# First norm: factor and modulation scale in one step, sums of squares by one addition and four products, first two projection tiles taken chunk by chunk

**Trace summary.** How to read it: one execution, slowest core, us unless ns; L and a number is a source line. 1 busy time by engine, 2 the same in 40 slices (tenths; PEclk the granted TensorE clock), 3 DMA queues, 4 the chain that set the end, 5 groups by cost and what they waited for, 6 DMA issues and landing times. The chain is left out here.

```text
span 2562.1 us, 27941 instructions
## 1 busy us (share of the span) xinstructions
PE 2291.0 (89%) x7615; PEld 1133.8 (44%) x7616; DVE 895.5 (35%) x2161; ACT 595.1 (23%) x1054; POOL 287.0 (11%) x460
## 2 busy tenths in 40 slices
PE   4698999999796898899999939999999999999993
PEld 1243555444453444455545414444444444444441
DVE  4546553026552333455466541211111111111211
ACT  3500011235541222334333211111111111111111
POOL 0001020100001000000002121111111111111111
PEclk8899999999897888799999959999999999999997
DMA  9224131422446344122246244675558788687962
GB/s 378 87 109 123 51 66 50 158 98 94 136 162 219 147 146 147 41 79 77 76 134 228 97 165 141 211 264 180 170 191 323 268 324 324 219 323 267 314 209 59
DMA packets 106526, 438.92 MB, mean 171 GB/s; under 512 B 14956, under 2 KB 53580, under 8 KB 85884
## 3 DMA queue, kind: packets, MB, share of 16 engines
q1 hardware_dynamic: 76160, 309.46, 32.4%
q0 software_dynamic: 26160, 113.16, 16.2%
q10 hardware_dynamic: 4112, 15.14, 1.5%
HBM read 356.39 MB, written 83.10 MB: 172 GB/s over the span
## 5 line engine op out<-in xcount | busy, mean ns | idle before, releaser
L2403 PE MATMUL bank<-arena 128*128 128x512 f32 x1120 | 492.4, 596 | 14.5 <-issue 14.5
L2098 PE MATMUL bank<-arena 128*128 128x512 f32 (+1 forms) x960 | 359.4, 534 | 19.5 <-ACTq L1003 19.5
L2403 PEld LDWEIGHTS bank<-arena 128*128 128x128 f32 x1120 | 212.4, 190 | 290.5 <-issue 290.5
L2319 PE MATMUL bank<-arena 128*128 128x512 f32 (+1 forms) x544 | 262.9, 619 | 0.2 <-DMA arena<-mix_d 0.2
L2098 PEld LDWEIGHTS bank<-arena 128*128 128x128 f32 x960 | 168.6, 192 | 206.4 <-issue 185.2
L2431 PE MATMUL bank<-arena 128*128 128x512 f32 x560 | 250.3, 600 | 10.0 <-issue 10.0
L1988 DVE COPY arena<-bank 128x512 f32<-128x512 f32 x50 | 34.6, 693 | 550.0 <-PE bank L2418 550.0
L2431 PEld LDWEIGHTS bank<-arena 128*128 128x128 f32 x560 | 103.7, 190 | 133.8 <-issue 130.7
L2319 PEld LDWEIGHTS bank<-arena 128*128 128x128 f32 (+1 forms) x544 | 97.1, 193 | 92.1 <-issue 91.1
L2250 PE MATMUL bank<-arena 128*128 128x64 f32 x568 | 95.9, 302 | 35.2 <-ACTq L1160 21.9
L1998 DVE TENSOR_TENSOR arena<-bank,arena 128x512 f32<-128x512 f32 (+1 forms) x50 | 34.5, 690 | 255.8 <-PE bank L2431 209.3
(11 more groups left out here) (461 smaller groups left out, 2697.4 us busy)
## 6 DMA issues: line engine op xcount, KB each, us to landing
arena<-wg SPq DMA_DIRECT2D x32, 2048.0 KB
arena<-wu SPq DMA_DIRECT2D x32, 2048.0 KB, 15.1
arena<-wd SPq DMA_DIRECT2D x32, 2048.0 KB, 8.2
arena<-mod_w SPq DMA_DIRECT2D x12, 2048.0 KB, 13.0
z_d<-arena ACTq DMA_DIRECT2D x12, 1056.0 KB, 6.4
arena<-z_d POOLq DMA_DIRECT2D x10, 1056.0 KB, 7.5
arena<-kc POOLq DMA_DIRECT2D x8, 1280.0 KB, 6.0
arena<-vc POOLq DMA_DIRECT2D x8, 1280.0 KB, 5.6
```

The costliest lines, as they stand in the source:

```text
L2098: ins = mm(bank[n % 2][:, 0:w], wz[:, i % 3, k, :], hT[:, k, t0:t0 + w], start=(k == 0), stop=(k == KT - 1))
L2319: ins = mm(bank[5 + q][0:r], l, wo[:, k, 512 * q:512 * q + 512], start=(k == 0), stop=(k == KT - 1))
L2403: ins = mm(bank[bk][:, :], xgT[:, s, k, :], m[w][:, k, :], start=(k == 0), stop=(k == KT - 1))
```

**Old kernel.**

| what | before |
|---|---|
| median of 3 runs | 2570.75 us |
| the profiled execution: its own time, its span | 2563.86 us, 2562.1 us |
| PE busy in the span | 2291.0 us (89%) |
| DVE, ACT, POOL busy | 895.5, 595.1, 287.0 us |
| mean granted TensorE clock | 0.939 |
| PE, busy tenths in slices 1 to 8 of 40 (64 us each) | 4 6 9 8 9 9 9 9 |
| DVE, the same slices | 4 5 4 6 5 5 3 0 |

**Computes.**

```python
mod = silu(c) @ mod_w + mod_b                 # c: 1 prompt row, 8 sample rows; mod_w: 1024 x 6144
sh1, sc1, g1, sh2, sc2, g2 = split(mod, 6)
h = (x * rsqrt(mean(x * x) + EPS) * norm_mix) * (1.0 + sc1) + sh1
z = h @ w_in                                  # 1024 x 2304: xa, ga, gb, gc, xb, uc, q, k, v
# four head groups (RG-LRU, gated conv, S5, windowed attention), out projection, gate g1,
# then a second norm with sh2, sc2, an MoE of 32 experts with top 2, and gate g2
```

**Patch.**

- Sums of squares: in place of one reduction over 8 blocks and one product with ones, VectorE adds blocks 4 to 7 to blocks 0 to 3, and TensorE does four products with ones that accumulate. The buffer of squares is now free after the products (`norm1_mm`), no longer after the sum.
- `scaled` multiplies each block by the modulation scale and the factor in one operation (eight of 512 columns); only chunk 4 keeps the old form. ScalarE's part of the modulation now adds the shift alone (scale 1.0), and so does VectorE's.
- Tiles 0 and 1 of the projection go chunk by chunk: (tile 0, chunk 0), (tile 1, chunk 0), (tile 0, chunk 1), and so on. Step `modp` 0, `s5par` and `modp` 1 now follow one another, after both tiles.
- The order of the work on ScalarE, VectorE and TensorE in the norm, and of the loads, is changed to match. `ZN` numbers the chunks of `z` in their new order.

```diff
--- before.py
+++ after.py
@@ -312,7 +312,7 @@
         def tile(i):
             return ([("qkv", i)] if i < NT else []) + ([("qkn", i - 1)] if 1 <= i <= NT else []) + ([("qkt", i - 2)] if i >= 2 else [])
 
-        SCHEDULE = [("mod",), ("norm1",), *zc(0), ("modp", 0), ("s5par",), *zc(1), ("modp", 1), *zc(2), ("modp", 2), ("s5tab", 0), *zc(3),
+        SCHEDULE = [("mod",), ("norm1",), *(("z", i, c) for c in range(5) for i in range(2)), ("modp", 0), ("s5par",), ("modp", 1), *zc(2), ("modp", 2), ("s5tab", 0), *zc(3),
                     ("s5prep", 0), ("modp", 3), *zc(4, 0, 1), ("s5a", 0, 0), *zc(4, 2), ("s5a", 0, 1), *zc(4, 3), ("s5a", 0, 2),
                     *zc(4, 4), *zc(5, 0), ("s5a", 0, 3), *zc(5, 1, 2), ("s5b", 0), *zc(5, 3, 4), *zc(6, 0), ("s5c", 0), ("s5tab", 1),
                     *zc(6, 1, 2, 3, 4), *zc(7, 0), ("s5prep", 1), *zc(7, 1, 2, 3), ("s5a", 1, 0), *zc(7, 4), *zc(8, 0), ("s5a", 1, 1),
@@ -394,6 +394,7 @@
 
         def batch(b):
             return range(4 * b, min(4 * b + 4, NT))
+        ZN = {s[1:]: n for n, s in enumerate(s for s in SCHEDULE if s[0] == "z")}
         TILES = {"A": 10, "s5prep": 4, "s5a": 4, "s5b": 5, "s5c": 8, "outA": 5, "outB": 5, "outC": 5, "glu": 10, "qkt": 1, "tab": 7}
         base = ring_plan(SCHEDULE, TILES)
         RB = 4
@@ -499,10 +500,10 @@
                 weights(3)
                 part(1)
                 first(0)
+                first(1)
                 part(2)
                 part(3)
                 part(4)
-                first(1)
                 first(2)
                 sp.dma_start(s5p[:, 0:3, :], A["s5p"]).then_inc(S("ld_s5"), 16)
                 sp.dma_start(s5b, A["s5b"]).then_inc(S("ld_s5"), 16)
@@ -532,7 +533,7 @@
 
             def z(step, i, c):
                 if c == 0 and 1 <= i <= 9:
-                    sp.wait_ge(S("z_mm"), 5 * i)
+                    sp.wait_ge(S("z_mm"), ZN[i - 1, 4] + 1)
                     sp.dma_start(wz[:, (i + 2) % 3], A["w_z"][i + 2]).then_inc(S(f"ld_wz{(i + 2) % 3}"), 16)
 
             def wq(step):
@@ -772,7 +773,7 @@
                 pool.dma_start(buf[0][:, 0:T], ztile(GB, 1)).then_inc(S("ld_gb"), 16)
 
             def s5prep(step, j):
-                pool.wait_ge(S("norm1_ss"), 5)
+                pool.wait_ge(S("norm1_mm"), 5)
                 link(pool.memset(toep, 0.0))
                 pool.wait_ge(S("s5_kern"), j + 1)
                 kern = buf[0][0:16, 1024:1024 + GH * P].rearrange("p (g m) -> p g m", g=GH)
@@ -980,7 +981,7 @@
                     t0, w = CHUNKS[c]
                     act.wait_ge(S(f"ld_x{c}"), 16)
                     if c:
-                        act.wait_ge(S("norm1_ss"), c)
+                        act.wait_ge(S("norm1_mm"), c)
                     link(act.activation(sqb[:, :, 0:w], hT[:, :, t0:t0 + w], ACT.Square))
                     act.sem_inc(S("norm1_sq"), 1)
 
@@ -999,26 +1000,31 @@
                     act.wait_ge(S("norm1_x"), c + 1)
                     for k in range(AFK):
                         link(act.activation(hT[:, k, t0:t0 + w], hT[:, k, t0:t0 + w], ACT.Identity,
-                                            bias=modT[:, k, 0:1], scale=sc1[:, k, 0:1]))
+                                            bias=modT[:, k, 0:1], scale=1.0))
                     act.sem_inc(S("h_ready"), 1)
                 squares(0)
                 rstd(0)
                 squares(1)
+                rstd(1)
                 affine(0)
                 squares(2)
-                rstd(1, 2)
+                evacuate(0, 0)
+                affine(1)
+                evacuate(1, 0)
+                rstd(2)
                 squares(3)
-                affine(1)
-                evacuate(0, 0)
+                evacuate(0, 1)
+                affine(2)
+                evacuate(1, 1)
+                rstd(3)
                 squares(4)
-                rstd(3, 4)
-                affine(2)
-                evacuate(0, 1)
+                evacuate(0, 2)
+                rstd(4)
                 affine(3)
-                evacuate(0, 2)
+                evacuate(1, 2)
 
             def z(step, i, c):
-                if i or c >= 3:
+                if i >= 2 or c >= 3:
                     evacuate(i, c)
 
             def evacuate(i, c):
@@ -1026,7 +1032,7 @@
                 t0, w = CHUNKS[c]
                 if c == 0 and i >= 2:
                     act.wait_ge(S(f"z_stored{i % 2}"), 16 * (i // 2))
-                n = 5 * i + c
+                n = ZN[i, c]
                 act.wait_ge(S("z_mm"), n + 1)
                 if sl == UC:
                     o = zst[:, i % 2].rearrange("p (s n) -> p n s", s=CL)[:, t0 // CL:(t0 + w) // CL, :]
@@ -1435,39 +1441,44 @@
                     dve.wait_ge(S("norm1_sq"), c + 1)
                     if c >= 2:
                         dve.wait_ge(S("norm1_mm"), c - 1)
-                    link(dve.tensor_reduce(ssum[:, c % 2, 0:w], sqb[:, :, 0:w].rearrange("p k t -> p t k"), AX.X, ALU.add))
+                    link(TT(sqb[:, 0:4, 0:w], sqb[:, 0:4, 0:w], sqb[:, 4:8, 0:w], ALU.add))
                     dve.sem_inc(S("norm1_ss"), 1)
 
                 def scaled(c):
                     t0, w = CHUNKS[c]
                     dve.wait_ge(S("norm1_rstd"), c + 1)
-                    x = hT[:, :, t0:t0 + w]
-                    link(TT(x, x, rst1[:, t0:t0 + w].unsqueeze(1).broadcast_to([P, KT, w]), ALU.mult))
+                    if c == 4:
+                        x = hT[:, :, t0:t0 + w]
+                        link(TT(x, x, rst1[:, t0:t0 + w].unsqueeze(1).broadcast_to([P, KT, w]), ALU.mult))
+                    else:
+                        for k in range(KT):
+                            x = hT[:, k, t0:t0 + w]
+                            link(STT(x, x, sc1[:, k, 0:1], rst1[:, t0:t0 + w], ALU.mult, ALU.mult))
                     dve.sem_inc(S("norm1_x"), 1)
 
-                def affine(c):
+                def shifted(c):
                     t0, w = CHUNKS[c]
                     for k in range(AFK, KT):
-                        link(TS(hT[:, k, t0:t0 + w], hT[:, k, t0:t0 + w], sc1[:, k, 0:1], modT[:, k, 0:1], ALU.mult, ALU.add))
+                        link(TS(hT[:, k, t0:t0 + w], hT[:, k, t0:t0 + w], modT[:, k, 0:1], None, ALU.add))
                     dve.sem_inc(S("hd_ready"), 1)
                 dve.wait_ge(S("ld_vec"), 16 * 2)
                 sums(0)
                 mod_rows(0)
-                scaled(0)
+                sums(1)
                 mod_rows(1)
                 mod_cols(0)
                 mod_cols(1)
-                sums(1)
-                affine(0)
+                scaled(0)
+                shifted(0)
                 sums(2)
                 scaled(1)
-                affine(1)
+                shifted(1)
                 sums(3)
+                scaled(2)
+                shifted(2)
                 sums(4)
-                scaled(2)
-                affine(2)
                 scaled(3)
-                affine(3)
+                shifted(3)
                 scaled(4)
                 for k in range(KT):
                     xs = hT[:, k, TP:T].rearrange("p (b s) -> p b s", b=NB)
@@ -2068,7 +2079,9 @@
                 pe.wait_ge(S("norm1_ss"), c + 1)
                 if c >= 2:
                     pe.wait_ge(S("norm1_rstd"), c - 1)
-                mm(bank[SUMB[c]][:, 0:w], ones, ssum[:, c % 2, 0:w], start=True, stop=True).then_inc(S("norm1_mm"), 1)
+                for q in range(4):
+                    ins = mm(bank[SUMB[c]][:, 0:w], ones, sqb[:, q, 0:w], start=(q == 0), stop=(q == 3))
+                ins.then_inc(S("norm1_mm"), 1)
 
             def norm1(step):
                 pe.wait_ge(S("ones_ready"), 1)
@@ -2097,11 +2110,8 @@
                 for k in range(KT):
                     ins = mm(bank[n % 2][:, 0:w], wz[:, i % 3, k, :], hT[:, k, t0:t0 + w], start=(k == 0), stop=(k == KT - 1))
                 ins.then_inc(S("z_mm"), 1)
-                if i == 0 and c == 0:
-                    sums(2)
-                if i == 0 and c == 1:
-                    sums(3)
-                    sums(4)
+                if i == 1 and c < 3:
+                    sums(c + 2)
 
             def lru(step, j):
                 pe.wait_ge(S("lru_y"), j + 1)
```

**After the run.** The kernel now needs 0.92% more time.

The changed kernel takes 2591.05 us (median of 5 runs, 2586.03 to 2593.95), the kernel before, beside it, 2566.36 us (5 runs, 2561.49 to 2571.59). The ratio is 1.0092, 95% interval 1.0075 to 1.011: slower by 23.6 us, between 19 and 28 us (the two medians are 24.7 us apart). The profiled execution has a span of 2584.1 us, where before had 2562.1 us. In these two executions the mean granted clock is 0.939, and PE's busy time is 12.8 us longer in the changed kernel.

What follows compares the result with a forecast made beforehand. TensorE bounds the kernel from the first projection product on; despite 10 us gained on two tiles, a 22 us stall starts modp 2 14 us late, plus about 1 us low clock: 2585.5 us, range 2577 to 2592 us.

Steps and rivals of the forecast that it cites:

- A stall of 22 us before `modp` 2: TensorE, ready at 176.5 us after tile 2, stalls 22 us until the weights land near 198.5 us.
- The load of the weights ends that stall: Weights of modp 2, issued after VectorE's modp 1, land 60.5 us after modp 0, near 198.5 us, and release TensorE.
- About 1 us of low clock after the stall: On TensorE after the stall before modp 2, about 1 us more goes to the low clock.
- The shift carries to the end: Later work hangs on modp 2 as before, so its start 14 us late carries to the kernel's end.
- The first two tiles gain 10 us, both ending near 131 us: Interleaved tiles 0 and 1 on TensorE end near 131 us instead of 141 us, a gain of 10 us.
- Eight fused operations: VectorE's scaling of a chunk in the norm: eight fused multiplications cost about 4.9 us.
- the forecast had 10: Remaining gaps and low clock on TensorE during the two tiles: about 10 us, most before chunk 3.
- the forecast had 7: The added products of ones on TensorE during the two tiles take about 7 us.
- the shift of chunk 3: Before chunk 3 lies most of the about 10 us of gaps and low clock; its shift waits behind chunk 4's factor.

**Why the prediction was right in direction and its sum too small.**

The main cause: `modp` 2 on TensorE waits for weights that SyncE asks for only when VectorE has done its `modp` 1, and VectorE comes to that behind `s5par`, 44.3 us after `modp` 0. Before the change a whole tile of the projection (29.46 us) stood between `modp` 0 and `modp` 1 and covered that; interleaving moved it ahead of both. With VectorE's `modp` 1 put into the middle of that chain, and nothing else changed, TensorE's wait of 21.85 us vanished and the kernel took 2563.4 us, where the changed kernel took 2591.05 us and the kernel before 2566 us.

- **A stall of 22 us before `modp` 2**: right. It measured 21.85 us. From the end of `modp` 0 to the start of `modp` 2 the forecast had 60.5 us; it was 60.0 us (145.8 to 205.8).
- **The load of the weights ends that stall**: right, with a second wait underneath that the forecast did not name. With the two loads issued as soon as TensorE had read the old weights, the wait was still 7.81 us, now for VectorE to read the PSUM bank, and the kernel took 2571.8 us.
- **About 1 us of low clock after the stall**: it measured 1.8 us (8.85 against 7.05 us).
- **The shift carries to the end**: right. `s5prep` starts 23.3 us late after the same wait of 3.77 us, and the ratio gives 23.6 us. The spans of the two profiled executions differ by 22.0 us.
- **The first two tiles gain 10 us, both ending near 131 us**: this is the step that failed. They ended at 138.73 us, a gain of 2.2 us. Of the 7.7 us missing, 4.4 us lie before the first projection product (59.4 us instead of the 55 of the forecast, which let it start as early as before), and 3.3 us behind it.
  - Eight fused operations were put at 4.9 us, half a microsecond over the one product of 4.43 us. They measured 6.27 us. The sizes on VectorE show why: a product of two tensors took 0.694 us for 512 elements per partition and 4.43 for 4096, and an addition of two 2.294 us for 2048, a cost of 0.16 us per instruction and about 1.04 ns per element, so seven more instructions cost 1.1 us; and the fused form takes 0.753 us for 512 elements, 0.06 us more than the plain product, or 0.5 us for eight; the gaps between them make up the rest, and in all it is 1.4 us more than the forecast had. The Trainium skill, VectorE: DVE Perf Modes, section "The TRN2 errata — SBUF-src ops pay a fixed extra latency per instruction", gives (N+151)/0.96 ns for an f32 addition of two tensors, 2291 ns at N = 2048; this trace agrees, with 2294 ns. The product took 694 ns at N = 512, where that formula comes to 691 ns. With one product for the factor again and the chain split, `modp` 0 started at 137.12 us, with the chain split alone at 139.92 us; the kernel took 2560.5 and 2563.4 us, with intervals that overlap.
  - The other 3 us are the modulation scale, which was ready at 48.9 us, 3.7 us later than before (45.2 us; of these 3.7 us the forecast's rounding of 54.5 to 55 us hid about half a microsecond). On TensorE four products with ones of chunk 1, at the low clock (5.3 us instead of 3.6), now stood ahead of the second turn of the modulation, and VectorE waited 3.78 us for that turn. The low clock is not all of it: in two other kernels with the same norm these products took 3.71 us, and the first projection product still began at 58.92 and 57.91 us. The forecast put this at nothing. It is read from the traces; no run puts the turn ahead again.
  - A fused operation needs the modulation scale, so all 6.27 us of chunk 0 came behind it. The plain product of before, which needs the factor alone, had run from 36.81 to 41.24 us, while the modulation was still in the making. So the late scale and the longer operations both delay the first projection product. No run moves the product back there.
  - From the first projection product on, waits of 2.10 and 5.94 us and about 4.3 us of low clock (what 79.3 us leave over two tiles of 29.46 us, the waits and the products with ones; the granted clock was 0.50 from 58 to 62 us and from 118 to 122 us) made 12.4 us; the forecast had 10. The products with ones took 8.1 us; the forecast had 7. The larger wait is the shift of chunk 3 on ScalarE, which is queued behind the factor of chunk 4; that one was foreseen.
- **The new norm by itself is no gain.** With the old order of the tiles and the new norm the kernel took 2574.7 us, and tile 0 ended 11.8 us later than before: 3.4 us before the first projection product, 6.0 us more of products with ones, 3.5 us more in the projection's own products, and no longer waits. The interleaving gains 14.0 us on top of it, and only their difference is left to pay for the stall.

So the forecast of +15 us fell short of the measured +23.6 us by nearly the whole of that one term, the gain of the first two tiles: 10 us forecast, 2.2 us measured. The forecast gave a range of 2577 to 2592 us, and that 2591.05 us lies in it owes something to luck: the forecast started from 2570.75 us, and the kernel before took 2566.36 us beside the changed one. As a shift, the range was +6 to +21 us, and the measured +23.6 us lies outside it.

**What to carry to other kernels.**

When a block of work on the critical engine is moved, ask what ran beside it on the other engines: the tile that was taken from between two steps was cover for a 44 us chain of small operations and for a load behind it. A load should wait for the buffer that it overwrites, not for an unrelated result that its queue happens to wait for first, and a short step on which others wait belongs ahead of, or inside, a long chain on the same engine. Removing one wait can show another just beneath it, here 7.8 us under 21.9 us, so order what must be ready by time before counting the gain. Fusing two factors into one operation makes it wait for the later of the two: here the first chunk's product had run while the other factor was still being made.

**What the runs showed of the hardware.**

- An operation on VectorE with two tensors and a scale per partition took 753 ns for 512 f32 elements (32 times, 752 to 755), 59 ns more than the product of two tensors (694 ns). With a tensor and scalars, each per-partition operand cost as much. For 256 elements such an operation took 296 ns with none and 355 ns with one, whether it did one multiplication or two; for 512 elements it took 489 ns with one and 549 ns with two.
- ScalarE's shift alone (scale an immediate 1.0) took 723 ns for 512 elements where scale and shift, both per partition, had taken 815 ns.
- After 21.85 us without products, the granted clock was 0.50 and the next 32 products took 8.85 us in place of 7.05. After the wait of 7.81 us, where the loads were issued early, it was 0.50 too, and they took 9.02 us. The shorter pause cost no less.
- What is not settled: with the scaling in two steps and the chain split, the kernel came out 6.1 us below the kernel before (ratio 0.9975), while `modp` 2 was only 2.0 us early (182.29 against 184.28 us). The interval of the ratio runs from 3.1 to 9.5 us below. What the rest is was not tried, and the trace cannot tell, as its execution took 2567.34 us, not 2560.46.
